# One order constant of a merged instruction order: the last group's stretch from 1.25 to 1.42

## The edit

The stretch of the last group (index 3, tiles 6 and 7 and the samples) goes from 1.25 to 1.42. Every use of it follows: the third span, mixers 6 and 7, the sample stage and the last feed get places that are further apart and later. No instruction, buffer or transfer is added or removed. The loop also computes `feed_at`, and `at_slot` looks at it when it decides on the gaps.

```diff
@@ -559,7 +559,7 @@
         feed_at[1] = (max(place, feed_at[0][0] + feed_us(0) * feed_at[0][1]) + 4.0, 1.05)
         place = feed_at[1][0] + (feed_us(1) + 6.0) * feed_at[1][1]
         for g in range(2, FEEDS):
-            stretch = (1.05, 1.25)[g - 2]
+            stretch = (1.05, 1.42)[g - 2]
             spans.append(Span(GROUP_TILES * (g - 1), GROUP_TILES, spans[-1], place, stretch))
             place = spans[-1].end() + 8.0
             for t in MIX_PHASES[g - 1]:
```

## The program it belongs to

```python
h = x + (sigmoid(gate_a) * (o_a @ w_branch_a) + sigmoid(gate_b) * (o_b @ w_branch_b)) @ w_out
xn = rmsnorm(h, norm_ffn)
q  = xn @ w_q                                  # 8 heads, two halves of 128
s1, s2 = q[..., 0] @ keys1, q[..., 1] @ keys2  # 128 scores each
idx, g = top16_of_pair_sums(top16(s1), top16(s2))   # 16 experts per head, 128 per token
act = gelu(einsum('pd,ped->pe', xn, u[idx]))   # a row of u for every (token, expert)
y   = rmsnorm(h + einsum('pe,ped->pd', softmax(g) * act, v[idx]), norm_final)
```

## The kernel as it stood

| | |
|---|---|
| device time, median of 3 | 3972.85 us (3971.47 to 3988.68) |
| profiled execution, its own time | 3975.92 us |
| its span | 3974.1 us, granted clock 0.856 |
| PE / DVE / POOL / ACT busy | 76% / 59% / 59% / 20% |
| `u` and `v` gathers (queue of POOL) | 1140.99 MB, 73.8% of the 16 DMA engines' span |
| directly issued transfers | 289.60 MB, 19.8% |
| chain that ended last | PE 32%, DMA 26%, POOL 22%, issue 9%, DVE 6% |

### Its profile

How to read it: one execution, slowest core, us unless ns; L and a number is a source line. 1 busy time by engine, 2 the same in 40 slices (tenths; PEclk the granted TensorE clock), 3 DMA queues, 4 the chain that set the end, 5 groups by cost and what they waited for, 6 DMA issues and landing times.

```text
span 3974.1 us, 39942 instructions
## 1 busy us (share of the span) xinstructions
PE 3031.9 (76%) x14004; PEld 1661.5 (42%) x14004; DVE 2340.6 (59%) x5917; ACT 807.3 (20%) x1924; POOL 2357.1 (59%) x2188
## 2 busy tenths in 40 slices
PE   8998778699677798789867677788866666666667
PEld 7887567578333355467623222344400100001111
DVE  3333777666677555566667567456566666665540
ACT  5474401433244001232224201001100000000000
POOL 0000444465687655566567667566677777777775
PEclk9999789899788899899977777899976787677999
DMA  3535799899999999999999999999999999999999
GB/s 137 180 134 200 237 377 361 297 412 413 360 367 336 399 410 368 362 384 412 413 376 364 360 378 394 399 408 411 399 409 409 409 408 403 409 404 367 398 409 347
DMA packets 434608, 1433.13 MB, mean 361 GB/s; under 512 B 50664, under 2 KB 119848, under 8 KB 414040
## 3 DMA queue, kind: packets, MB, share of 16 engines
q0 software_dynamic: 313344, 1140.99, 73.8%
q1 hardware_dynamic: 121064, 289.60, 19.8%
HBM read 1375.43 MB, written 56.16 MB: 360 GB/s over the span
## 4 chain that ended last, share of the span: by engine, by line
PE 32%; DMA 26%; POOL 22%; issue 9%; DVE 6%; ACT 3%; SPq 2%; POOLq 0%; ACTq 0%; DVEq 0%
DMA e_v_rows<-in_v,e_expT 19%; POOL e_v_rows L1969 11%; POOL e_u_rows L1959 10%; PE e_o_ps L2267 7%; PE O L1868 5%; PE X L1833 3%; DVE e_u_rows L2183 2%; PE X L1850 2%; DMA jb_w<-in_w_big 1%; PE X L921 1%; PE X L923 1%; PE X L922 1%; PE e_o_ps L921 1%; DMA n_st<-in_state 1%; PE e_o_ps L922 1%
## 5 line engine op out<-in xcount | busy, mean ns | idle before, releaser
L1959 POOL DMA_INDIRECT e_u_rows<-in_u,e_expert x1024 | 1119.8, 1094 | 1033.3 <-DVE e_expert L2112 394.1
L2267 PE MATMUL e_o_ps<-e_v_rows,e_zw 128*32 128x512 f32 x4352 | 1245.0, 763 | 563.4 <-DMA e_v_rows<-in_v,e_expT 551.3
L2183 DVE CUSTOM_DVE_ANT_0 e_u_rows<-e_u_rows,e_xn 128x1024 f32<-128x1024 f32 x1088 | 1326.7, 1220 | 548.3 <-DMA e_u_rows<-in_u,e_expert 416.2
L1969 POOL DMA_INDIRECT e_v_rows<-in_v,e_expT x1088 | 1173.1, 1078 | 546.9 <-issue 280.0
L2267 PEld LDWEIGHTS e_o_ps<-e_v_rows,e_zw 128*32 128x32 f32 x4352 | 208.0, 123 | 1473.9 <-DMA e_v_rows<-in_v,e_expT 1136.9
L1833 PE MATMUL X<-m_hold,f_ring 128*128 128x384 f32 (+1 forms) x768 | 233.9, 462 | 35.9 <-DMA f_ring<-in_w_feed 29.9
L1868 PE MATMUL O<-m_hold,f_ring 128*128 128x384 f32 (+1 forms) x768 | 232.5, 457 | 0.7 <-issue 0.7
L875 DVE TENSOR_TENSOR jb_wl<-jb_w,jb_wh 128x512 fp32r<-128x512 f32 (+1 forms) x200 | 132.2, 690 | 169.0 <-ACT jb_wh L791 168.8
L1833 PEld LDWEIGHTS X<-m_hold,f_ring 128*128 128x128 f32 x768 | 146.2, 194 | 128.2 <-DMA f_ring<-in_w_feed 31.0
L1868 PEld LDWEIGHTS O<-m_hold,f_ring 128*128 128x128 f32 x768 | 144.7, 193 | 78.0 <-issue 12.1
L791 ACT ACTIVATE jb_wh<-jb_w 128x512 fp32r<-128x512 f32 (+1 forms) x200 | 120.4, 628 | 150.3 <-PE X L923 54.7
(11 more groups left out here) (344 smaller groups left out, 4508.9 us busy)
## 6 DMA issues: line engine op xcount, KB each, us to landing
f_ring<-in_w_feed SPq DMA_DIRECT2D x60, 1024.0 KB, 8.1
jb_w<-in_w_big SPq DMA_DIRECT2D x48, 1024.0 KB
ja_w<-in_w_big SPq DMA_DIRECT2D x24, 1024.0 KB
a_ring<-in_w_feed SPq DMA_DIRECT2D x20, 1024.0 KB, 5.1
e_v_rows<-in_v,e_expT POOLq DMA_INDIRECT x1088, 9.3
e_u_rows<-in_u,e_expert POOLq DMA_INDIRECT x1024, 9.9
z_feat<-jb_stage SPq DMA_DIRECT2D x64, 192.0 KB, 6.8
e_sc<-scores SPq DMA_DIRECT2D x35, 256.0 KB, 6.4
```

Source lines behind the costliest of these rows:

```text
L1959: pool.indirect_dma_start(u_ring[:, count % U_RING, :], None, u_dram, bass.IndirectOffsetOnAxis(ap=index, axis=0)).then_inc(u_got[count % ...
L1969: pool.indirect_dma_start(v_ring[:, count % V_RING, :], None, v_dram, bass.IndirectOffsetOnAxis(ap=expT[:, t % 2, n:n + 1], axis=0)).then_ ...
L2183: dve.tensor_tensor_reduce(u_ring[:, count % U_RING, :], u_ring[:, count % U_RING, :], xn[t % 2][:, :], 1.0, 0.0, ALU.mult, ALU.add, dots[ ...
L2267: last = pe.matmul(o_ps[32 * j:32 * (j + 1), cols], zw[:, part % 2, j, hot_col:hot_col + 32], v_ring[:, (first + j) % V_RING, cols], start ...
```

## Measured

New time over old: 1.0074, so slower.

The changed kernel is slower: 4009.85 us (median of 8 executions, 4001.73 to 4020.71) against 3978.59 us for the kernel before, timed beside it (8 executions, 3971.47 to 3990.36). The ratio is 1.0074, with a 95% interval of 1.0057 to 1.0090; between the medians lie 31 us. The profiled execution's span is 4008.1 us, against 3974.1 before.

A forecast was written before the change was run, and what follows sets the result against it. The prediction took the DMA engines to bound the kernel where the change acts. From 3973 us it took off 8 us of idle DMA time won back and added 17 us for the last feed's gap: 3982 us, range 3956 to 4006.

The forecast's parts named there:

- The DMA engines bound the kernel there, and the bytes don't change: Last group's stages: DMA engines bound, 0.97 to 1.02 busy; row phase alone 1.03 at 409 GB/s; bytes unchanged.
- A gap of 43 opens at slot 736, as a smaller one had for the third feed, and costs 17 us: Last feed: second head scored at 2481, slot 736 needing it at 2446; slots onward move back by 43, costing 17 us.
- The third feed's handoff: Third feed, kernel before: gap of 14, DMA share 0.80 and 0.78, about 9 us lost, VectorE waiting 24.5 us.
- Spreading wins back 8 us of idle DMA time in mixers and sample: Mixers, sample and neighbouring stages: spreading wins back time in which the DMA engines idle, a gain of 8 us.
- The sum, 3982 us, and the range up to 4006: Whole kernel: 3973 - 8 + 17 = 3982 us, the likeliest time, with a range of 3956 to 4006.
- The strongest way to the other side: Mixers and sample: rows fill waits, rate rises halfway to 409 GB/s, buffers hide gap; some 3953 us; faster over 0.5%: 0.15.

## Looking back

### Why the prediction was wrong

The kernel fetches its `u` and `v` rows slot by slot and merges the other stages (span, mixers, sample, feed) into this row work by their places, nominal times that set only the order of issue. The prediction was a sum: 3973 us, less 8 us of idle DMA time won back in mixers and sample, plus 17 us for a gap in the row slots, 3982 us, with a range of 3956 to 4006. Measured were 4009.85 us against 3978.59.

The main cause: the wider stretch puts the last feed's queries so late that the order opens a gap of 43 nominal us in the row slots at slot 736, since rows must come behind their scores. There PE works off queries for 44 us (2856.7 to 2900.6 us) with no row work among them, VectorE waits 35.9 us for scores, no gather is issued for some 36 us, and the DMA share falls to 0.42 in a stretch of 25 us. With the stages before it left as they were and the last feed alone moved, so that the gap opens, the kernel took 3994.17 us against 3978.66 us: 15.5 us of some 31.

The second cause: the wider mixers. With span, mixers and sample wide but the last feed narrow enough for no gap, the kernel took 3989.3 us, 10.6 us more than before. With the two mixers then set back it took 3978.69 us, no different from before (3979.36 us beside it); that moves their pieces to other places and makes them narrower, and which of the two counts is taken up below. The two parts add up to 26 us of the 31, within what their intervals leave open.

Point by point:

- *The DMA engines bound the kernel there, and the bytes don't change.* Right. The rate in undisturbed row work is 409 GB/s before and after, and the whole loss can be read as time in which less than that moved.
- *A gap of 43 opens at slot 736, as a smaller one had for the third feed, and costs 17 us.* Right, in place, mechanism and size: 15.5 us with the gap alone. The third feed's handoff in the kernel before, a gap of 14 with a wait of 24.5 us for scores, was a fair model of it, and the buffered rows hid about half: 44 us without row work on PE cost 15 to 20.
- *Spreading wins back 8 us of idle DMA time in mixers and sample.* This is the step that failed, and in its sign. The wide stages without the gap lost 10.6 us; the missing time between 2000 and 2625 us (what this stretch moved less than 409.5 GB/s would have, as time) rose from 45.0 to 62.1 us in single executions. The prediction took idle DMA time before as a thing that room between the stage's instructions can only shrink. But a stretch moves each piece of stage work to another place in the row stream, and new stalls can arise. One that the trace shows: the end of a row tile (128 tokens of row work), which had fallen between two mixers, now fell into the middle of one, and the share in the 25 us behind it went from 1.03 to 0.72. Width as such is not what costs: with the same stretch of 1.42 and the row slots ahead of the gap spaced wider, the missing time in these stages was 46.4 us and the kernel took 3963.58 us.
- *The sum, 3982 us, and the range up to 4006.* With the gain of 8 replaced by the 10.6 lost, the gap's 17 by 15.5, and 3978.7 us as the start, the sum is 4005 us. The measured 4009.85 us lies just above the range, and 5 us over this sum; no run accounts for these 5 us, which the intervals can cover. The sum also began from the 3973 us of three executions, where later ones gave 3979.
- *The strongest way to the other side: 3953 us if the buffers hide the gap whole and the rate in the stages rises.* It came about in no kernel with the gap. With the gap's time dealt out to the 384 slots ahead of it, the same stretch of 1.42 took 3963.58 us, 15 us less than before.

The Trainium skill, page "PSUM — Partial Sum Buffer", section "Engine vs sequencer instructions", calls the queues of ScalarE, VectorE and GpSimd strict FIFO. This trace agrees: while VectorE waited 35.9 us for the scores, none of its dot products ran, and POOL, held 36.3 us by one `v` gather, issued no `u` gather either.

What stays open is which stalls make up the 10.6 us of the wide mixers, and why they cost nothing when the slots before 736 were widened with them (missing time of 46.4 us in place of 64.3). The tile end inside a mixer can't be the whole answer: it is there with the mixers set back and with the slots widened too, with shares of 0.85 and 0.75 in the 25 us behind it, and neither kernel lost anything. What the widened slots won back lies later, from 2250 to 2625 us (15.6 us missing in place of 33.8). Nor is it known why that kernel is 15 us faster than the kernel before. No run moved single pieces of the stages. At a stretch of 1.34, with no gap, the kernel was 5.6 us over before, with an interval that reaches none.

### What to carry to other kernels

Where one constant sets the places of a background stage, work out what else reads it: here a rule that keeps rows behind their scores turned a wider spacing into one lump without rows. If time must be given to a stage that is due, deal it out over the many slots ahead of the due one; the same 43 nominal us cost 15 us as a lump and, dealt out, nothing that showed in the DMA rate of the last feed (0.3 us missing in place of 22.1). Idle time of the bounding resource inside a stage is no proof that spreading the stage recovers it: look at what each piece of the stage will meet at its new place, and measure it. The deepest dip in a trace need not be the one that costs, since the kernel with the gap dealt out kept its dip at 2125 us and was the fastest.

### What the runs showed that was not expected

Eight buffers of each kind carried the DMA engines through about half of a pause of 44 us: the gap's window from 2850 to 2875 us still moved 411 GB/s, the next one 145. That fits an estimate of 21 us for eight pairs of gathers, from the row phase's 77 pairs in 200 us (2.6 us a pair). And a wait of VectorE for scores of 12.0 us, with row work on PE around it, left the DMA share at 1.03.

The kernel with the gap dealt out was meant only to take the loss apart, and came out 15 us faster than the kernel before (3963.58 us, ratio 0.9958, 0.9945 to 0.9972).
